# Output products of two mixing layers and a convolution, split by rows of their weights

**Profiler page.** How to read it: one execution, slowest core, us unless ns; L and a number is a source line. 1 busy time by engine, 2 the same in 40 slices (tenths; PEclk the granted TensorE clock), 3 DMA queues, 4 the chain that set the end, 5 groups by cost and what they waited for, 6 DMA issues and landing times.

```text
span 2386.2 us, 35754 instructions
## 1 busy us (share of the span) xinstructions
PE 2130.1 (89%) x13608; PEld 1418.6 (59%) x13608; DVE 1142.6 (48%) x1769; ACT 560.1 (23%) x889; POOL 65.5 (3%) x96
## 2 busy tenths in 40 slices
PE   7999999999999999999999987777779998777775
PEld 5999465999899645899875432222239643222222
DVE  3887677878887866887644210000027421000002
ACT  3343133333433223343342100000023110000001
POOL 0000000000000000000200000000000000000000
PEclk8999999999999999999999999999999999999999
DMA  9986865989688785888834999999997699999997
GB/s 337 334 296 246 303 253 184 299 297 321 232 286 296 248 301 184 295 290 309 282 138 162 356 410 410 410 410 409 410 387 255 242 372 409 410 410 410 410 410 286
DMA packets 290915, 758.16 MB, mean 318 GB/s; under 512 B 17616, under 2 KB 127472, under 8 KB 290720
## 3 DMA queue, kind: packets, MB, share of 16 engines
q1 hardware_dynamic: 283904, 737.34, 82.5%
q0 software_dynamic: 6688, 19.78, 2.5%
q10 hardware_dynamic: 256, 0.13, 0.0%
HBM read 756.01 MB, written 1.18 MB: 317 GB/s over the span
## 4 chain that ended last, share of the span: by engine, by line
PE 55%; DMA 21%; SPq 13%; DVE 5%; ACT 3%; issue 2%; DVEq 1%; ACTq 0%
PE psum L817 21%; DMA W<-in_w_exp_up 16%; SPq L550 11%; PE psum L829 10%; PE psum L1183 3%; PE psum L1277 3%; DMA W_mod<-in_mod_w 3%; PE psum L857 3%; PE psum L885 3%; PE psum L735 1%; PE psum L1068 1%; DMA W<-in_w_exp_down 1%; DVE mod_acc L1653 1%; PE psum L1197 1%; PE psum L1232 1%
## 5 line engine op out<-in xcount | busy, mean ns | idle before, releaser
L817 PEld LDWEIGHTS psum<-parts 128*128 128x128 f32 x4224 | 517.8, 192 | 10.1 <-issue 3.2
L817 PE MATMUL psum<-parts 128*128 128x256 f32 x4224 | 520.9, 283 | 1.9 <-ACT parts L1314 1.7
L1183 PE MATMUL psum<-W,scr 128*32 128x512 f32 x1936 | 247.0, 602 | 79.4 <-DMA W<-in_w_exp_up 76.0
L735 PE MATMUL psum<-k_ones,k_ident 128*128 128x256 f32 x1044 | 278.9, 398 | 0.0
L1653 DVE SCALAR_TENSOR_TENSOR mod_acc<-W_mod,cond,mod_acc 128x1024 f32<-128x1024 f32 x196 | 251.8, 1285 | 53.1 <-issue 27.9
L2200 DVE TENSOR_TENSOR scr<-scr,psum 128x256 f32<-128x256 f32 x32 | 13.5, 422 | 541.6 <-ACT scr L1573 541.6
L735 PEld LDWEIGHTS psum<-k_ones,k_ident 128*128 128x128 f32 x1044 | 183.1, 190 | 138.4 <-issue 121.6
L829 PE MATMUL psum<-parts 128*128 128x512 f32 x1056 | 257.8, 393 | 0.0
L1811 DVE TENSOR_TENSOR parts<-W,parts 128x1024 fp32r<-128x1024 f32 x176 | 207.2, 1219 | 56.5 <-ACT parts L1365 56.5
L1216 PE MATMUL psum<-W,scr 128*32 128x256 f32 x2048 | 133.3, 384 | 98.3 <-DMA W<-in_w_exp_down 82.1
L829 PEld LDWEIGHTS psum<-parts 128*128 128x128 f32 x1056 | 192.6, 188 | 45.3 <-DVE parts L1824 7.4
(11 more groups left out here) (312 smaller groups left out, 1781.0 us busy)
## 6 DMA issues: line engine op xcount, KB each, us to landing
W<-in_w_exp_down SPq DMA_DIRECT2D x128, 1024.0 KB
W_mod<-in_mod_w SPq DMA_DIRECT2D x123, 1024.0 KB, 5.6
W<-in_w_exp_gate SPq DMA_DIRECT2D x242, 512.0 KB, 14.7
W<-in_w_exp_up SPq DMA_DIRECT2D x242, 512.0 KB, 15.7
W<-in_ffn_w_gate SPq DMA_DIRECT2D x44, 1024.0 KB, 8.6
W<-in_ffn_w_up SPq DMA_DIRECT2D x44, 1024.0 KB, 11.0
W<-in_ffn_w_down SPq DMA_DIRECT2D x44, 1024.0 KB, 10.0
W<-in_w_in SPq DMA_DIRECT2D x24, 1024.0 KB, 8.6
```

The lines of the kernel that those rows point to most:

```text
L735: pe.matmul(psum[:, bank, 0:256], ident[:, :], K["ones"][:, :].unsqueeze(1).to_broadcast([P, 2, P]), start=True, stop=True, skip_group_che ...
L817: ins = pe.matmul(psum[:, 4 + t % 2, S * g:S * g + S], w[:, t % 2, g, kc, :], u[:, kc, :], start=(n == 0 and kc == 0), stop=(n == 2 and kc ...
L1183: ins = pe.matmul(psum[32 * q:32 * q + 32, 4, :].rearrange("p (g n) -> p g n", g=2), xe_now[:, b, :], w[:, :, q, :], start=(b == 0), stop= ...
```

**Timings so far.**

| | us |
|---|---|
| median of 3 runs | 2396.47 (2392.96 to 2397.64) |
| the profiled execution | 2388.11 |
| its span, first to last instruction | 2386.2 |
| TensorE busy | 2130.1 (89%) |
| VectorE busy | 1142.6 (48%) |
| ScalarE busy | 560.1 (23%) |
| mean granted clock of TensorE | 0.993 |

**Task.**

```python
for l in range(DEPTH):
    ...
    y = _swiglu(_modulate(x, sh1, sc1), ffn1_w_gate[l], ffn1_w_up[l], ffn1_w_down[l])
    x = _post_norm(x, y, g1, FFN_RES, ln_gain[l, 0], ln_bias[l, 0])
    y = _token_mixer(_modulate(x, sh2, sc2), w_in[l], w_out[l])
    x = _post_norm(x, y, g2, 1.0, ln_gain[l, 1], ln_bias[l, 1])
    y = _swiglu(_modulate(x, sh3, sc3), ffn2_w_gate[l], ffn2_w_up[l], ffn2_w_down[l])
    x = _post_norm(x, y, g3, FFN_RES, ln_gain[l, 2], ln_bias[l, 2])
```

```python
    y_ret = ...   # retention, 4 x 128 columns, normalised per head, times silu(g)
    y_dil = ...   # dilated attention, 4 x 64 columns
    y_sb = ...    # stick-breaking attention, 4 x 64 columns
    y = jnp.concatenate([y_ret, y_dil, y_sb], -1).astype(h.dtype)
    return y @ w_out
```

**Modification.** times_rows is cut into a function that does given blocks of one token tile (and given halves), so that the calls of one product can stand in several places; PSUM accumulation starts at the first block of `order` and stops at its last. No product is added or left out.

In the first block's mixers p21 comes ahead of values(4) and values(5), into bank 0, and the retention outputs go to banks 4 and 5. The dilated and stick-breaking columns (blocks 4 to 7) are turned ahead of the values, into banks 6 and 7, and copied by ScalarE into a part of kT (y_back). Behind the values come the calls for blocks 4 to 7 of tile 0 and 4, 5 of tile 1; then the wait for y, the turn of blocks 0 to 3 (copied by VectorE alone), blocks 6 and 7 of tile 1, blocks 0 to 3 of tile 0, row_sum(4), and tile 1's rest by halves. ScalarE makes the SiLU ahead of the root. The eight dummies of keep_running(7, 8) go.

In the second block's mixer blocks 4 to 7 of tile 1 stand ahead of the wait for y, those of tile 0 behind the transposes. In the convolution tile 0's first six blocks wait for f5 only, and the dummies go.

```diff
-            def times_rows(src, slots, between=lambda: None):
...
+            def times_rows(src, at, t, blocks, order, halves=(0, 1)):
+
+                for kc in blocks:
                     w = part(W[:, at[kc // 2], :], 0, 2, D)
...
+                    for h in halves:
+                        ins = pe.matmul(psum[:, 2 * t + h, :], src(kc)[:, P * t:P * t + P], w[:, kc % 2, 512 * h:512 * h + 512],
+                                        start=(kc == order[0]), stop=(kc == order[-1]), skip_group_check=True)
                 return ins
...
@@ mixer, TensorE
                 scores(5)
                 pe.wait_ge(m_act.s, m_act.at("ev20", l))
-                pe.wait_ge(mod_taken, l * JOBS_LAYER + (FIRST_JOBS + 2 * PAIRS - 1))
+                project(2, 1, 0)
+                pe.wait_ge(m_dve.s, m_dve.at("r5", l))
+                pe.wait_ge(m_dve.s, m_dve.at("y3", l))
...
+                y_turned(4)
+                y_turned(6)
                 values(4)
                 values(5)
-                project(2, 1, 4)
-                keep_running(7, 8)
-                turn(y_tok, lambda t: (m_dve.s, m_dve.at("y", l)))
-                turned(l * 4 + 2)
-                times_rows(uT, lambda u: slot(MIX_IN_USES + u), lambda: row_sum(4)).then_inc(m_pe.sig("out"), 1)
+                order = (4, 5, 6, 7, 0, 1, 2, 3)
+                at = {u: slot(MIX_IN_USES + u) for u in range(4)}
+                pe.wait_ge(mod_taken, l * JOBS_LAYER + (FIRST_JOBS + 2 * PAIRS - 1))
+                pe.wait_ge(tr_act, l * 4 + 4)
+                times_rows(y_now, at, 0, (4, 5, 6, 7), order)
+                times_rows(y_now, at, 1, (4, 5), order)
+                pe.wait_ge(m_dve.s, m_dve.at("y", l))
+                y_turned(0)
+                y_turned(2)
+                times_rows(y_now, at, 1, (6, 7), order)
+                pe.wait_ge(tr_dve, l * 4 + 4)
+                times_rows(y_now, at, 0, (0, 1, 2, 3), order).then_inc(acc_t0, 1)
+                row_sum(4)
+                times_rows(y_now, at, 1, (0, 1, 2, 3), order, (0,)).then_inc(acc_half, 1)
+                times_rows(y_now, at, 1, (0, 1, 2, 3), order, (1,)).then_inc(m_pe.sig("out"), 1)
...
@@ second block's mixer, TensorE
+            times_rows(lambda kc: uT[:, kc, :], at, 1, (4, 5, 6, 7), order)
             pe.wait_ge(m2_dve.s, m2_dve.at("y"))
...
+            times_rows(lambda kc: uT[:, kc, :], at, 0, (4, 5, 6, 7), order)
             pe.wait_ge(m2_act.s, m2_act.at("yT0"))
             pe.wait_ge(m2_dve.s, m2_dve.at("yT1"))
...
@@ convolution, TensorE
-            keep_running(0, 6)
+            at = {u: in_slot("cout", u) for u in range(4)}
+            conv_out = lambda kc: conv_yT[:, kc, :]
+            pe.wait_ge(cv_dve.s, cv_dve.at("f5"))
+            times_rows(conv_out, at, 0, range(6), range(KC))
             pe.wait_ge(cv_dve.s, cv_dve.at("f7"))
...
@@ mixer, ScalarE
                 row_out(3)
+                evacuate(2, 1, 0)
+                for b in range(2):
+                    act.wait_ge(tr_pe, (l * 4 + 2) * 4 + b + 1)
+                    ins = act.activation(y_back[:, 2 * b:2 * b + 2, :], part(psum[:, 6 + b, :], 0, 2, S), copy)
+                ins.then_inc(tr_act, 1)
+                act.drain()
+                act.activation(proj[:, :, RG:RG + 512], proj[:, :, RG:RG + 512], ACT.Silu).then_inc(m_act.sig("silu_g"), 1)
                 act.wait_ge(m_dve.s, m_dve.at("gn_var", l))
                 act.activation(rstd[:, :], rstd[:, :], ACT.Sqrt).then_inc(m_act.sig("gn_sqrt"), 1)
...
@@ mixer, VectorE
-                turn(l * 4 + 2)
+                for b in range(2):
+                    dve.wait_ge(tr_pe, (l * 4 + 2) * 4 + b + 3)
+                    ins = dve.tensor_copy(uT[:, 2 * b:2 * b + 2, :], part(psum[:, 6 + b, :], 0, 2, S))
+                ins.then_inc(tr_dve, 1)
                 mixer_blocks(4)
```

More of the change, by code:

```diff
@@ L248, in build @@
         kT = carve(6144, 6, S)
+        y_back = kT[:, 2:6, :]
         att = [part(att_0, 0, 2, 3 * P), y_tok[:, :, 0:3 * P]]
@@ L358, in build @@
         m_pe = steps("mixer_pe", "p30 p31 p40 p41 p50 qk2 p51 qk3 p00 qk4 qk5 A0 p01 A1 B0 p10 C0 A2 B1 p11 C1 A3 B2 p20 C2 "
-                     "qk0 qk1 B3 A4 C3 A5 C4 C5 p21 out".split())
+                     "qk0 qk1 B3 A4 C3 A5 p21 C4 C5 out".split())
         m_act = steps("mixer_act", "ev30 ev31 ev40 ev41 ev50 qk2 ev51 ev00 qk4 exp0 ev01 ln1 PT0 ev10 exp2 a1 ev11 PT2 ln3 "
-                      "ev20 qk0 a3 gn_sqrt ev21 silu_g".split())
+                      "ev20 qk0 a3 ev21 silu_g gn_sqrt".split())
         m_dve = steps("mixer_dve", "rot1 qk3 qk5 max0 p0 na1 rot0 lk1 max2 s1 y0 am1 p2 y1 na3 lk3 y2 qk1 s3 r4 am3 r5 y3 "
@@ L944, in values @@
                         if kind == RET:
-                            o = [psum[:, t, w * h:w * h + w] for t in range(TT)]
+                            o = [psum[:, 4 + t, w * h:w * h + w] for t in range(TT)]
                         else:
@@ L1009, in mixer, with y_turned, y_now @@
                 pe.wait_ge(m_act.s, m_act.at("ev20", l))
-                pe.wait_ge(mod_taken, l * JOBS_LAYER + (FIRST_JOBS + 2 * PAIRS - 1))
+                project(2, 1, 0)
+                pe.wait_ge(m_dve.s, m_dve.at("r5", l))
+                pe.wait_ge(m_dve.s, m_dve.at("y3", l))
+                def y_turned(kc):
+                    for q in range(2):
+                        for t in range(TT):
+                            ins = pe.transpose(psum[:, 6 + kc // 2 % 2, S * q + P * t:S * q + P * t + P],
+                                               y_tok[:, t, P * (kc + q):P * (kc + q) + P], ident[:, :])
+                    ins.then_inc(tr_pe, 1)
+                def y_now(kc):
+                    return y_back[:, kc - 4, :] if kc >= 4 else uT[:, kc, :]
+                y_turned(4)
+                y_turned(6)
                 values(4)
                 values(5)
-                project(2, 1, 4)
-                keep_running(7, 8)
-                turn(y_tok, lambda t: (m_dve.s, m_dve.at("y", l)))
-                turned(l * 4 + 2)
-                times_rows(uT, lambda u: slot(MIX_IN_USES + u), lambda: row_sum(4)).then_inc(m_pe.sig("out"), 1)
+                order = (4, 5, 6, 7, 0, 1, 2, 3)
[13 more added lines that the diff above has]
+                times_rows(y_now, at, 1, (0, 1, 2, 3), order, (1,)).then_inc(m_pe.sig("out"), 1)
             for job in range(FIRST_JOBS):
@@ L1122, in _ @@
                     qk2(n + 3)
+            order = (4, 5, 6, 7, 0, 1, 2, 3)
+            at = {u: in_slot("out", MIXOUT_S[u]) for u in (2, 3)}
+            times_rows(lambda kc: uT[:, kc, :], at, 1, (4, 5, 6, 7), order)
             pe.wait_ge(m2_dve.s, m2_dve.at("y"))
@@ L1129, in _ @@
                 ins.then_inc(m2_pe.sig(f"yT{b}"), 1)
+            times_rows(lambda kc: uT[:, kc, :], at, 0, (4, 5, 6, 7), order)
             pe.wait_ge(m2_act.s, m2_act.at("yT0"))
             pe.wait_ge(m2_dve.s, m2_dve.at("yT1"))
-            times_rows(uT, lambda u: in_slot("out", MIXOUT_S[u])).then_inc(m2_pe.sig("out"), 1)
+            at.update({u: in_slot("out", MIXOUT_S[u]) for u in (0, 1)})
+            times_rows(lambda kc: uT[:, kc, :], at, 0, (0, 1, 2, 3), order).then_inc(acc_t0, 1)
+            times_rows(lambda kc: uT[:, kc, :], at, 1, (0, 1, 2, 3), order, (0,)).then_inc(acc_half, 1)
+            times_rows(lambda kc: uT[:, kc, :], at, 1, (0, 1, 2, 3), order, (1,)).then_inc(m2_pe.sig("out"), 1)
             def experts(layer):
@@ L1281, in _ @@
                 ins.then_inc(cv_pe.sig(f"f{fb}"), 1)
-            keep_running(0, 6)
+            at = {u: in_slot("cout", u) for u in range(4)}
+            conv_out = lambda kc: conv_yT[:, kc, :]
+            pe.wait_ge(cv_dve.s, cv_dve.at("f5"))
+            times_rows(conv_out, at, 0, range(6), range(KC))
             pe.wait_ge(cv_dve.s, cv_dve.at("f7"))
-            times_rows(conv_yT, lambda u: in_slot("cout", u)).then_inc(cv_pe.sig("out"), 1)
+            times_rows(conv_out, at, 0, (6, 7), range(KC)).then_inc(acc_t0, 1)
+            times_rows(conv_out, at, 1, range(KC), range(KC), (0,)).then_inc(acc_half, 1)
+            times_rows(conv_out, at, 1, range(KC), range(KC), (1,)).then_inc(cv_pe.sig("out"), 1)
             experts(1)
@@ L1296, in mod_row @@
                               ).then_inc(mod_stored, 16)
[L1298 to L1304, removed]
             def turn_tiles(inst, s, split=False):
@@ L1682, in columns @@
                 dve.drain()
[L1684 to L1690, removed]
             def turn_tiles(inst, split=False, between=lambda: None):
@@ L2018, in mixer @@
                     for h in range(NH):
-                        dve.bn_stats(stats[:, NH * t + h, :], psum[:, t, RDV * h:RDV * h + RDV])
+                        dve.bn_stats(stats[:, NH * t + h, :], psum[:, 4 + t, RDV * h:RDV * h + RDV])
                 dve.drain()
```

23 lines of the change are left out of this document (1 added, 22 removed).

**Estimate beforehand.** A first-block mixer's end was taken to follow when VectorE may start the mod_blocks; in the second block's mixer and convolution VectorE waits for TensorE. +11.8 − 2.4 − 3.2 = +6.2 on 2396.5 gave 2402.7 us, range 2396 to 2409.

**After the run.** Run time stayed within half a per cent, up by 0.29%.

| | before | after |
|---|---|---|
| median of 12 runs each, on one chip | 2394.57 (2388.18 to 2401.03) | 2400.53 (2398.5 to 2403.7) |
| the profiled execution's span | 2386.2 | 2400.5 |
| mean granted clock of TensorE in it | 0.993 | 0.983 |
| TensorE, VectorE, ScalarE busy | 2130.1, 1142.6, 560.1 | 2140.5, 1142.3, 556.8 |

After by before is 1.0029, with 95% between 1.0018 and 1.004: slower by 5.96 us of medians, beyond the noise and far inside 2%. The forecast was +6.2; its 2402.7 was counted from the first three runs' median, 2396.47, where twelve give 2394.57.

What follows compares the result with a forecast made beforehand.

Steps and rivals of the forecast that it cites:

- The mixers, +5.9 each: First block's two mixers: mod_blocks start 5.9 us later and the mixer's end moves by the same, +11.8 for two.
- the new wait: TensorE in the first block's mixers: row_sum(4) waits 3.5 us for the last mod_block, without reaching the end.
- bounds +2.8 and +9: One first-block mixer's loss: +2.8 if nothing of TensorE's queue stood ahead of y, +9 with the clock.
- Out 2.0 earlier: First block's mixers: TensorE's output product ends at 396.3, 2.0 us earlier than 398.30, without reaching the end.
- Rival (a): First block's mixers: TensorE's clock falls after idling nearly 7 us, +9 to +12, about 2406.5; chance 0.13.
- The second block's mixer, −2.6 at the product's end, −2.4 taken: 8 calls fill TensorE's wait: out 2.6 us earlier, last scaling −1.9; −2.4 taken, bounds −1.7 and −4.1.
- The convolution, −3.2: Dummies go and 12 calls need only f5, so all moves 3.2 us earlier; bounds −3.2 and −1.7.
- rival (b): Second block: the DMA stream absorbs the two gains, leaving +11.8, 2408.3; chance 0.08.
- Rival (c): First block: TensorE sets the mixers' end, so out's −2.0 counts in each, sum −9.6, 2386.9; chance 0.08.
- Rival (d): First block's mixers: y isn't held up by TensorE's queue, +2.8 per mixer, sum 0.0, 2396.5; chance 0.11.
- The table load: ScalarE's second load, behind the SiLU, ends at 365.3, ahead of the variance at 366.2; at 2.66 the root waits 0.5 more.
- The sum: Whole kernel: +11.8 for two mixers, −2.4 second block's mixer, −3.2 convolution, together +6.2 us; chance 0.60.

Runs made afterwards that it cites:

- e3: The changed kernel with the four calls for blocks 4 and 5 of tile 1 moved from ahead of y's transposes to behind them; 1.0003 to the kernel before.
- e4: The changed kernel with VectorE's eight row 4 passes spread: four ahead of the retention statistics, two between y and its copies, two behind; 0.9923 to the kernel before.
- e5: The changed kernel with only the first two of VectorE's eight row 4 passes ahead of the retention statistics; 1.0012 to the kernel before.
- e8: The changed kernel with dummy calls in TensorE's new idle times in the mixers, ahead of row_sum(4) and around the norm tiles; 1.002 to the kernel before.
- e2: The kernel before with only the second block's mixer and the convolution split, first block's mixers as they were; 0.9973 to the kernel before.
- e1: The changed kernel with the second block's mixer and the convolution as before, only the first block's mixers split; 1.0057 to the kernel before.
- e6: The kernel before, nothing split, with four of VectorE's eight passes moved ahead of its wait for the SiLU; 1.0009 to the kernel before.
- e7: The kernel with passes spread four, two, two, plus dummies ahead of the second norm tile and the first expert; 0.9936 to the kernel before.

**Why the prediction came out right.**

**What bounds the mixers: shown.** Their end follows VectorE's mod_blocks, of which the last counts. Moved back by 5.6 in the change, by less in e3, forward in e4, they took the gate multiplication and the last scaling with them each time; in e5 it was the last pair's wait that set by how much. The output weights had landed when they were wanted sooner: no idle time stands ahead of the 12 calls at 362.77.

**The mixers, +5.9 each: measured +5.5 in VectorE's part.** From the stage's start to the last scaling it was 49.76 and 49.32 and is 55.25 and 54.83. The steps, each counted from the stage's start: retention statistics 10.46 (10.55 forecast), transposes of y 20.6 (21.0), gate multiplication 43.87 (44.25), the new wait 3.62 (3.5). The 0.4 comes with TensorE, whose retention sums and 12 calls took a little less than counted. Of the bounds +2.8 and +9, the lower is what e3 comes near to.

**"Out 2.0 earlier": missed.** It came at 389.04 + 9.63 = 398.67, 46.2 us behind the stage's start where by the same reading it had been 45.5 (391.43 + 7.03 − 352.95), so 0.7 later. The step counted row_sum(4) and the 16 matmuls behind the new wait at full clock. Their window (us of it, then busy us and count of PE, PEld, DVE, ACT, POOL, then the granted clock, DMA share, GB/s), with that of the second dummies behind it:

```profile
388.00:392.00 4.00, 3.97 (x12) 1.61 (x13) 4.00 (x4) 0.00 (x0) 0.00 (x0) 0.50 0.00 0
...
404.00:408.00 4.00, 4.00 (x12) 3.13 (x12) 2.99 (x8) 2.47 (x8) 0.00 (x0) 0.53 1.09 370
```

After 3.62 us without work the granted clock was 0.50, which is 1.2 GHz, and the 16 matmuls took 9.63 instead of 7.0. In e3 and e5, where the wait was 0.69 and 1.88, the same matmuls took 7.13. The prediction had the wait and didn't draw the consequence that it drew for the idle time behind out. As out wasn't on the path, the miss cost the sum nothing. (The Trainium skill, "TensorE: Matmul & The Clock Gate", section What's actually happening: the throttled state is the default and activity releases it; the trace agrees, in both places.)

**Rival (a), the clock: the mechanism is there, its price is small.** The idle time ahead of the first norm tile was 3.49, not 6.7, since out was late. Dummies and transposes then ran at a clock of 0.53, so that the second tile, scaled at 408.57, was turned from 409.27 on instead of at once, and from the last scaling to the FFN it takes 4.98 where before took 4.39 (407.10 − 402.71). That is 0.6 in layer 0 and 0.9 in layer 1, the rest of +6.1 and +6.4. The 3 us that the rival allowed did not come. They didn't come either where the idle time was as long as the rival had it: it is 6.42 in both mixers of e3 and e5, and from the last scaling to the FFN they take 4.45 and 4.78, and 5.23 and 4.88. e8 puts both mixers together at some 2 us (1.0029 − 1.002), within an uncertainty of the same size, and its layer 1 at 1.0.

**The second block's mixer, −2.6 at the product's end, −2.4 taken: measured −2.9. The convolution, −3.2: measured −3.5.** Each is 0.3 better: where one group of matmuls follows another at once their records overlap by some 0.16 us (the product starts at 1871.92, ahead of 1872.08), and the prediction set them end to end. At the last scaling, which the −2.4 allowed for, the first is −2.5. e2 shows the gain by itself, and kept, so **rival (b)** falls. The experts' transfers start with TensorE, as the earlier trace rows had it: SyncE sends the first behind the product 0.03 us after its end both before (1290.68) and after (1302.01), and goes on 1.1 and 1.2 us behind the first expert's start (1317.18 and 1329.67).

**Rival (c)** falls for the change (e1 is slower, not faster), and e6 shows the point from which it holds. **Rival (d)** didn't occur, since the queue was as long as counted; e3 builds it and gives 1.0003, where the prediction put a sum of 0.0.

**The table load.** ScalarE of the changed kernel:

```profile
361.06 1.28 ACT L1495 ACT_TABLE_LOAD   x1
362.35 1.06 ACT L1495 ACTIVATE scr<-scr 128x1024 f32<-128x1024 f32 x1
363.43 1.28 ACT L1497 ACT_TABLE_LOAD   x1
365.65 0.21 ACT L1497 ACTIVATE rstd<-rstd 128x8 f32<-128x8 f32 x1 [0.94 <-DVE rstd L2035]
```

The second load ended at 364.71, and the root waited 0.94 us for VectorE's variance. The SiLU starts 0.01 us behind the first load's end. (The Trainium skill, "ScalarE: Activation LUTs", section What ACT_TABLE_LOAD costs, makes the 2.66 us of a switch up of some 1.28 for the load and 1.38 for a drain. The load is as in the trace. The 2.66 would have held the root until 366.1, an estimate from the page's figure; it started at 365.65.)

**The sum.** +6.2 was made of +11.8, −2.4 and −3.2. The changed profile has +6.1, +6.4, −2.9 and −3.5. Errors cancel: VectorE's part of the mixers lost 0.8 less than forecast, the clock behind it cost 1.5 that the sum had at nothing, and the second block gained 0.8 more. That the +6.1 meets the medians' 5.96 so closely is luck besides. It hangs on ending the second block's stages at the product: up to the first expert's start they gain only 1.8 (54.92 against 56.75 from V15's end) and 1.05 (53.87 against 54.92 from the last conv matmul) in this profile, at a granted clock of 0.50 from 1306 to 1310, and in e2 1.65 and 3.5.

**What stays open.** e4 reaches the FFN's first matmul 51.2 and 49.8 us behind p21's start in its two mixers, where by the same count (from the end of scores(5)) before took 54.3 and 53.9: 7.2 us in all, less than its last scaling gains (4.2 and 4.1), as in layer 0 1.05 of it goes to transposes and dummies at a lower clock ahead of the FFN. With 6.4 in the second block that is 13.6 of 16.5 us. The rest wasn't traced to a place.

**What to carry to other kernels.**

Before an engine's idle time is filled by reordering, find out which other engine's queue sets the end of the stage, and what in the reordering delays that engine: here p21 and 12 matmul calls pulled ahead filled TensorE's waits and pushed VectorE's eight passes 5.6 us back. Work that is queued in order behind a late producer though it doesn't need it, such as these passes, is what should move, and, where it frees buffers, far enough that the buffers it frees send their next transfers. In these mixers relieving VectorE alone gave nothing that shows (1.0009), splitting the product alone lost 0.57%, and both together with the second block's split gave 0.77%.

**What the runs showed that I had not expected.**

- The same 64 matmuls of a first expert took 7.07, 8.63 to 8.77, or 10.04 us in different executions, but for e7 each behind an idle time of 1.53 or 1.54 us. The kernel before showed 7.07 in both stages, e1 with the same code there 8.77. One pair of profiles shows 14.3 us where the medians differ by 6.
- Idle times of 3.62 and 3.49 us ended with a granted clock of 0.50 and 0.53; at that clock 16 matmuls took 9.63 us, against 7.03 to 7.13 elsewhere.
- Keeping the clock up in the profile (e7) did not show in the median.
